# A gated output norm split differently over the engines, with its first weight products placed between the spreads

**Profile.** The page is one execution under the profiler, slowest core; times in us unless marked ns, Lnnn a source line. Parts: engine busy times, 40 slices in busy tenths (PEclk is TensorE's granted clock), DMA queues, the critical chain, the costliest instruction groups (busy, mean ns, idle before and its releaser), DMA issues. The chain is left out here.

```text
span 1518.1 us, 37276 instructions
## 1 busy us (share of the span) xinstructions
PE 1448.0 (95%) x13627; PEld 1264.0 (83%) x13627; DVE 920.8 (61%) x1797; ACT 795.8 (52%) x1607; POOL 336.8 (22%) x519
## 2 busy tenths in 40 slices
PE   8999999999999999799999999998999979999998
PEld 7999976677767766489999999996677769999997
DVE  5898554555465455664777753435677776777731
ACT  6767645666557556543544442324666654544531
POOL 2343044243454433410000000105233200000000
PEclk9999999999999999889999999998999999999999
DMA  7765363434543533535555666737566535555651
GB/s 204 243 193 169 96 126 64 101 76 104 104 121 71 109 71 84 131 98 139 151 154 138 173 155 121 231 125 241 177 189 204 167 115 149 139 153 151 176 135 35
DMA packets 288066, 211.98 MB, mean 140 GB/s; under 512 B 29813, under 2 KB 279701, under 8 KB 287586
## 3 DMA queue, kind: packets, MB, share of 16 engines
q1 hardware_dynamic: 278748, 179.05, 44.8%
q0 software_dynamic: 8880, 30.48, 7.1%
q10 hardware_dynamic: 340, 1.12, 0.2%
HBM read 187.76 MB, written 22.85 MB: 139 GB/s over the span
## 5 line engine op out<-in xcount | busy, mean ns | idle before, releaser
L689 PE MATMUL psum<-h_rounded,weights_low 128*128 128x320 f32 x1248 | 394.2, 316 | 2.2 <-DVE weights_low L665 2.2
L691 PE MATMUL psum<-h_rounded,weights_high 128*128 128x320 f32 x1248 | 387.9, 311 | 0.0
L690 PE MATMUL psum<-weighted_x_low,weights_high 128*128 128x320 f32 x864 | 267.4, 310 | 0.0
L689 PEld LDWEIGHTS psum<-h_rounded,weights_low 128*128 128x128 f32 x1248 | 235.4, 189 | 8.8 <-DVE weights_low L665 2.9
L691 PEld LDWEIGHTS psum<-h_rounded,weights_high 128*128 128x128 f32 x1248 | 235.6, 189 | 0.0
L665 DVE TENSOR_TENSOR weights_low<-sbuf_resident,weights_high 128x2048 fp32r<-128x2048 f32 x88 | 201.0, 2287 | 28.9 <-ACT weights_high L650 28.8
L650 ACT CAST weights_high<-sbuf_resident 128x2048 fp32r<-128x2048 f32 x89 | 168.1, 1892 | 95.1 <-PE psum L691 60.9
L1374 ACT COPY sbuf_resident<-psum 64x256 f32<-64x256 f32 x256 | 108.3, 423 | 129.7 <-PE psum L1311 127.4
L690 PEld LDWEIGHTS psum<-weighted_x_low,weights_high 128*128 128x128 f32 x864 | 166.0, 192 | 0.2
L757 POOL COPY sbuf_stages<-sbuf_stages 128x2 f32<-128x2 f32 (+1 forms) x76 | 35.5, 467 | 448.6 <-DVE sbuf_stages L2103 383.5
L749 ACT ACTIVATE sbuf_stages<-sbuf_stages,sbuf_resident 128x336 f32<-128x336 f32 (+1 forms) x76 | 44.1, 581 | 166.0 <-DVE sbuf_stages L2103 163.5
(11 more groups left out here) (499 smaller groups left out, 2964.8 us busy)
## 6 DMA issues: line engine op xcount, KB each, us to landing
sbuf_resident<-in_ffn_w_up_dram SPq DMA_DIRECT2D x88, 512.0 KB, 4.8
sbuf_resident<-in_gdn_w_in_dram SPq DMA_DIRECT2D x48, 512.0 KB, 4.9
sbuf_resident<-in_ffn_w_down_dram SPq DMA_DIRECT2D x32, 704.0 KB, 6.5
sbuf_resident<-in_cache_nsa_kv_dram SPq DMA_DIRECT2D x256, 64.0 KB
sbuf_stages<-in_state_gdn_s_dram POOLq DMA_DIRECT2D x16, 512.0 KB, 8.2
out_gdn_s_sample_dram<-sbuf_stages SPq DMA_DIRECT2D x16, 512.0 KB, 4.0
sbuf_resident<-in_gdn_w_out_dram SPq DMA_DIRECT2D x16, 512.0 KB, 5.6
sbuf_stages<-in_cache_nsa_kv_dram POOLq DMA_DIRECT2D x64, 128.0 KB, 3.1
```

Of the source, the lines that this page charges most:

```text
L689: pe.matmul(out, w_lo, x_hi_tile, start=first, stop=False)
L690: pe.matmul(out, w_hi, x_lo_tile, start=False, stop=False)
L691: return pe.matmul(out, w_hi, x_hi_tile, start=False, stop=last)
```

**Timings so far.**

| what | value |
|---|---|
| median of three runs | 1522.45 us (1520.68 to 1523.34) |
| the profiled execution, its own time | 1520.06 us |
| its span in the trace | 1518.1 us |
| TensorE busy | 1448.0 us, 95% of the span |
| VectorE, ScalarE, GpSimd busy | 61%, 52%, 22% |
| from 575 to 628 us (last core pair): TensorE busy, granted clock | 49.43 of 53 us, 1.00 |
| from 628 to 654 us (norm): TensorE busy, granted clock | 16.70 of 26 us, 0.67 |
| from 670 to 712 us (projection): TensorE busy, granted clock | 42.00 of 42 us, 1.00 |

**Task.**

```python
def rms_norm_times_gate_and_project(o, z, out_norm_w, w_out):   # cut from gdn_mixer
    o, s_new = chunk_gated_delta(q, k, v, g, beta, s0)          # o: tokens x 16 heads x 128
    o = rms_norm(o, out_norm_w) * jax.nn.silu(z.reshape(b, t, GDN_V_HEADS, GDN_DV))
    return o.reshape(b, t, GDN_V_DIM) @ w_out                   # 2048 -> 1024
```

**Patch.** GpSimd, while it goes through the core, multiplies the gate of the pair before by that pair's output, and squares the output in place; the last pair's gate and squares are left to VectorE and ScalarE after the core. The sums read the squares from `o_heads`. The weight `out_norm` is applied as a scalar in the multiply by the spread inverse. TensorE issues the products of the first output unit tile by tile between the spreads. All low parts of the 16 tiles move to VectorE, and GpSimd makes the weights' low parts of units 0 and 1. The load of output unit 0 is written at the end of the compression's queue program, ahead of a wait for the last compression product.

```diff
@@ sp_compress, after the last store_pair
+            sp.wait_ge(C["pe"].sem, c_count("pe", "t3", UNITS_CMP - 1))
+            load_out_weights(sp, 0)
             sp.wait_ge(C["pe"].sem, c_count("pe", "o", UNITS_CMP - 1))
+
+        def load_out_weights(sp, u):
+            w = UNITS["gdn_out"][0] + u
+            sp.wait_ge(unit_done, w - RING + 1)
+            for dst, src in single_source(ins["gdn_w_out"][0], VH)(u, slot(w)):
+                sp.dma_start(dst, src).then_inc(w_in[w % RING], 16)
@@ pool_core_pair, after low_part_of(5), low_part_of(6)
+            if not is_first:
+                heads = bass.ds(2 * i - 2, 2)
+                pool.tensor_tensor(z[:, heads, :], z[:, heads, :], o_heads[:, heads, :], ALU.mult)
+                pool.tensor_tensor(o_heads[:, heads, :], o_heads[:, heads, :], o_heads[:, heads, :], ALU.mult)
@@ act_gate_norm
-            for n, g in enumerate(ACT_PAIRS):
...
-                act.activation(squares[g], o_heads[:, 2 * g:2 * g + 2, :], ACT.Square).then_inc(S6["act"].sem, S6["act"].step(f"sq{g}"))
+            act.activation(last_squares, o_heads[:, VH - 2:VH, :], ACT.Square).then_inc(S6["act"].sem, S6["act"].step("squares"))
...
-                if j == 11:
+                if j == 2:
                     high_part(act, "gdn_out", 0, 1, VH, free=True)
@@ pe_gate_norm, after the sums and the wait for the inverse
+            for j in range(4):
+                spread(j)
+            w = UNITS["gdn_out"][0]
+            tile = single_tile(VH)
+            for k in range(VH):
+                if k + 4 < VH:
+                    pe.wait_ge(S6["dve"].sem, S6["dve"].count(f"out{k}"))
+                    spread(k + 4)
+                if k == 0:
+                    pe.wait_ge(lo_done, w + 1)
+                    pe.wait_ge(lane_free[1], free_count("gdn_out", 0, 0, 1))
+                pe.wait_ge(x_lo, SPLITS["gdn_out"][0] + k + 1)
+                last = three_products(pe, bank("gdn_out", 0, 1)[:, 0:T], tile(hi_ring[w % RING], k, 1), tile(ring_lo[w % RING], k, 1),
+                                      o_hi[:, k, :], o_lo[:, k, :], k == 0, k == VH - 1)
+            last.then_inc(unit_done, 1)
@@ pool_gate_norm
-            for g in POOL_PAIRS:
-                o = o_heads[:, 2 * g:2 * g + 2, :]
-                pool.tensor_tensor(squares[g], o, o, ALU.mult).then_inc(S6["pool"].sem, S6["pool"].step(f"sq{g}"))
             low_part(pool, "gdn_out", 0, VH)
-            for j in POOL_TILES:
-                pool.wait_ge(x_hi, SPLITS["gdn_out"][0] + j + 1)
-                pool.tensor_tensor(o_lo[:, j, :], z[:, j, :], o_hi[:, j, :], ALU.subtract).then_inc(S6["pool"].sem, S6["pool"].step(f"low{j}"))
+            low_part(pool, "gdn_out", 1, VH)
@@ dve_gate_norm
-            for g in range(3):
-                gated(g)
+            dve.tensor_tensor(z[:, VH - 2:VH, :], z[:, VH - 2:VH, :], o_heads[:, VH - 2:VH, :], ALU.mult).then_inc(dve_steps.sem, dve_steps.step("gated"))
...
-                dve.tensor_tensor(z[:, j, :], z[:, j, :], psum[:, SPREAD_BANKS[j % 4], 0:T], ALU.mult).then_inc(dve_steps.sem, dve_steps.step(f"out{j}"))
-                if j == 7:
-                    gated(3)
+                dve.scalar_tensor_tensor(out=z[:, j, :], in0=z[:, j, :], scalar=out_norm, in1=psum[:, SPREAD_BANKS[j % 4], 0:T],
+                                         op0=ALU.mult, op1=ALU.mult).then_inc(dve_steps.sem, dve_steps.step(f"out{j}"))
                 if j >= 2:
                     tile_low(j - 2)
...
-            low_part(dve, "gdn_out", 1, VH)
             low_part(dve, "gdn_out", 2, VH)
```

More of the change, by code:

```diff
@@ L701, in multiply_unit @@
                     if from_tile is not None and k >= from_tile and l == lanes[0]:
[L703 to L706, removed]
+                        pe.wait_ge(x_lo, SPLITS[name][0] + k + 1)
                     last = three_products(pe, bank(name, j, l)[:, 0:T], tile(hi, k, l), tile(lo, k, l), high(k), low(k),
@@ L1856, in build @@
         space.at = scratch
-        sq6 = [space.take(2, T) for _ in range(5)]
+        last_squares = space.take(2, T)
         inv16 = space.take(T)
@@ L1860, in build @@
         SPREAD_BANKS = (4, 5, 6, 7)
[L1861 to L1867, removed]
+        S6 = dict(pe=steps("gate_norm_pe", ["sums"] + [f"wide{j}" for j in range(VH)]),
+                  act=steps("gate_norm_act", ["squares", "root"]),
+                  dve=steps("gate_norm_dve", ["pick0", "pick1", "gated", "inv"] + [f"out{j}" for j in range(VH)]))
         o_hi = rounded("gated_high", o_heads)
@@ L1873, in act_gate_norm @@
         def act_gate_norm(act):
-            for n, g in enumerate(ACT_PAIRS):
-                if n >= 3:
-                    act.wait_ge(S6["pe"].sem, S6["pe"].count(f"sum{ACT_PAIRS[n - 3]}"))
-                act.activation(squares[g], o_heads[:, 2 * g:2 * g + 2, :], ACT.Square).then_inc(S6["act"].sem, S6["act"].step(f"sq{g}"))
-            act.wait_ge(S6["pe"].sem, S6["pe"].count("sum7"))
+            act.activation(last_squares, o_heads[:, VH - 2:VH, :], ACT.Square).then_inc(S6["act"].sem, S6["act"].step("squares"))
+            act.wait_ge(S6["pe"].sem, S6["pe"].count("sums"))
             act.activation(inv16, psum[:, 0, 0:T], ACT.Sqrt, bias=eps_col, scale=1.0 / DK).then_inc(S6["act"].sem, S6["act"].step("root"))
@@ L1892, in pe_gate_norm @@
             pe.wait_ge(S6["dve"].sem, S6["dve"].count("pick1"))
[L1893 to L1901, removed]
+            for j in range(VH):
+                if j == VH - 2:
+                    pe.wait_ge(S6["act"].sem, S6["act"].count("squares"))
+                rows = slice(32 * (j % 4), 32 * (j % 4) + 32)
+                last = pe.matmul(psum[rows, 0, 0:T], pick_rows[:, 3 - j // 4:35 - j // 4], o_heads[:, j, :] if j < VH - 2 else last_squares[:, j - VH + 2, :],
+                                 start=j < 4, stop=j >= VH - 4)
@@ L1902, in pe_gate_norm, with spread @@
+            last.then_inc(S6["pe"].sem, S6["pe"].step("sums"))
             pe.wait_ge(S6["dve"].sem, S6["dve"].count("inv"))
-            for j in range(VH):
+            def spread(j):
                 rows = slice(32 * (j % 4), 32 * (j % 4) + 32)
-                if j >= 4:
-                    pe.wait_ge(S6["dve"].sem, S6["dve"].count(f"out{j - 4}"))
                 pe.matmul(psum[:, SPREAD_BANKS[j % 4], 0:T], ident[rows, rows.start + j // 4:rows.start + j // 4 + 1].to_broadcast([32, P]), inv16[rows, :],
@@ L1930, in dve_gate_norm @@
             dve.memset(xpg[0][:, 0:GP], 0.0)
[L1932 to L1935, removed]
             def tile_low(j):
-                if j not in POOL_TILES:
-                    dve.wait_ge(x_hi, SPLITS["gdn_out"][0] + j + 1)
-                    dve.tensor_tensor(o_lo[:, j, :], z[:, j, :], o_hi[:, j, :], ALU.subtract).then_inc(x_lo, 1)
-            for g in range(3):
-                gated(g)
+                dve.wait_ge(x_hi, SPLITS["gdn_out"][0] + j + 1)
+                dve.tensor_tensor(o_lo[:, j, :], z[:, j, :], o_hi[:, j, :], ALU.subtract).then_inc(x_lo, 1)
+            dve.tensor_tensor(z[:, VH - 2:VH, :], z[:, VH - 2:VH, :], o_heads[:, VH - 2:VH, :], ALU.mult).then_inc(dve_steps.sem, dve_steps.step("gated"))
             dve.wait_ge(S6["act"].sem, S6["act"].count("root"))
@@ L1947, in dve_gate_norm @@
                 dve.wait_ge(S6["pe"].sem, S6["pe"].count(f"wide{j}"))
-                dve.tensor_tensor(z[:, j, :], z[:, j, :], psum[:, SPREAD_BANKS[j % 4], 0:T], ALU.mult).then_inc(dve_steps.sem, dve_steps.step(f"out{j}"))
-                if j == 7:
-                    gated(3)
+                if j == VH - 2:
+                    dve.wait_ge(dve_steps.sem, dve_steps.count("gated"))
+                dve.scalar_tensor_tensor(out=z[:, j, :], in0=z[:, j, :], scalar=out_norm, in1=psum[:, SPREAD_BANKS[j % 4], 0:T],
+                                         op0=ALU.mult, op1=ALU.mult).then_inc(dve_steps.sem, dve_steps.step(f"out{j}"))
                 if j >= 2:
@@ L1954, in dve_gate_norm @@
             tile_low(VH - 1)
-            dve.wait_ge(S6["pool"].sem, S6["pool"].count(f"low{POOL_TILES[-1]}"))
-            dve.memset(xpg[1][:, 0:GP], 0.0).then_inc(x_lo, len(POOL_TILES))
-            dve.wait_ge(lo_done, UNITS["gdn_out"][0] + 1)
-            low_part(dve, "gdn_out", 1, VH)
+            dve.memset(xpg[1][:, 0:GP], 0.0)
+            dve.wait_ge(lo_done, UNITS["gdn_out"][0] + 2)
             low_part(dve, "gdn_out", 2, VH)
@@ L1961, in dve_gate_norm, with pe_add @@
             norm_f0.dve_inverse(dve)
-        def pe_add(pe, name, high, low, kn, from_tile=None):
+        def pe_add(pe, name, high, low, kn, from_tile=None, from_unit=0):
             w0, n = UNITS[name]
             pe.wait_ge(x_lo, split_count(name) if from_tile is None else SPLITS[name][0] + from_tile)
-            with pe.Fori(0, n // 4) as i:
+            for u in range(from_unit, 4 * (from_unit > 0)):
+                multiply_unit(pe, name, 0, u, single_tile(kn), high, low, kn, lanes=(1,))
```

(6 more changed lines are left out.)

**Effect.** New time over old: 1.010, so slower.

The changed kernel takes 1536.08 us (median of six runs, 1531.83 to 1542.66); the kernel before, timed beside it, 1522.03 us. The ratio is 1.010, with a 95% interval of 1.0079 to 1.0122: 14 us slower. The profiled execution has a span of 1533.1 us, against 1518.1.

A forecast was written before the change was run, and what follows sets the result against it. The first output unit's end was taken as the bound, TensorE mostly waiting before it. Fourteen or so tiles from 648, plus last products, end at 660 to 661, about 2 us before 662.63: 1520.4 us, range 1516.8 to 1523.6.

The forecast's parts named there:

- The interleaving gives back about 2 us: First output unit: products between spreads, 0.8 to 0.9 us a tile, end it at 660 to 661, about 2 us sooner.
- The other side: First output unit: half clock, 1.3 us a tile, end near 666, 1526 us; chance of slower by over 0.2%: 0.19.
- The weights come no sooner: Norm: output weights' load still stands behind the last state stores in the sync queue; ScalarE idle until 637.75 for them.
- The earlier gating and squares: Before the norm's reciprocal: worth about 2.3 us, but run into the same wait for the output weights.
- The work that GpSimd takes on in the core: Core pairs: two 640-column products, about 2.5 us against 1.75 us idle; overrun falls before slack, put at nothing.
- GpSimd's second low part of weights: Before the first unit's tiles: making unit 1's low part can hold VectorE another 3.8 us, to about 648.
- Start of the first product: First output unit: tile 0 can begin at about 643.6, where products before began only at 653.60.

**Why the prediction was wrong.**

The main cause, shown: the matmul that spreads one head's inverse uses 32 of the array's 128 rows, and when single spreads are put between full-height products, TensorE needs 2.46 us for each of ten tiles, at half clock (granted clock 0.50) to the end of the first output unit. The norm and projection, from the first load of the output weights to the first load of the next projection's, took 74.9 us instead of 60.1. Putting the products between the spreads as the only change to the kernel before took 1535.62 us, about as much as the whole change (1536.08), with 73.0 us for norm and projection; the whole change with its spreads made over 128 rows took 1522.13 us, as much as the kernel before (1522.35 beside it), with 60.8 us for them.

Two costs lie in it, and the four durations of a tile that were measured part them. Those at full clock come from the changed kernel with 17 extra matmuls on TensorE ahead of its first tiles (32 rows) and from the one with spreads over 128 rows, once its clock had risen:

| one spread and three products | at half clock | at full clock |
|---|---|---|
| spread over 32 rows | 2.46 us | 1.37 us |
| spread over 128 rows | 1.87 us | 0.98 us |

Across a row is the clock: 1.1 us a tile with the 32-row spreads. Down a column is the gap around a 32-row spread, in which it overlaps with neither neighbour: 0.59 us a tile at half clock, 0.39 us at full. In the kernel before the gap hardly showed: the spreads followed each other, each in another group of 32 rows, and the first four took 1.45 us together at half clock.

The Trainium skill, in "TensorEngine Tiling (Array Packing)", section "Key Properties", says that going from one tiling mode of the array to another drains TensorE. The traces agree in what they show: the next product starts 1.37 us after a 32-row spread and 0.61 us after a 128-row spread, at the same clock, and before that product's weights no weights were loading for 0.86 us in the one case and for 0.20 us in the other.

Point by point:

- *The interleaving gives back about 2 us, since a tile costs VectorE's 0.8 to 0.9 us.* This is the step that failed. TensorE, not VectorE, set the pace, at 2.46 us a tile, with VectorE waiting 1.51 us in each for the spread; the first unit ended some 15 us later than before, counted from the weights' load, instead of 2 us sooner. The sum gave the spread no time on TensorE, which was taken to be mostly waiting from 628 us to the first unit's end at 662.63; the trace of before has it busy for 16.70 us of 628 to 654 and all of 654 to 662. A spread alone among products stood nowhere in that trace. Even with spreads over 128 rows the kernel only came back to the time before: no run showed the gain of 2 us.
- *The other side: the clock stays at half, a tile costs 1.3 us, 1526 us in all.* This was the rival, held to be the less likely. The clock did stay at half, but the tile was mis-sized, 2.46 us for 1.3: the gap was not in it, as a 32-row spread by itself held the next product back for 1.37 us. So the time came out 10 us above this rival's, too.
- *The weights come no sooner.* Right. ScalarE waited for them until 642.64, 9.0 us after the norm's first instruction, against 9.2 us before.
- *The earlier gating and squares are worth about 2.3 us before the reciprocal and run into that wait.* Right in the mechanism, a little small in the size: the reciprocal began 3.3 us after the stage's start instead of 6.5 us, and ScalarE's wait for the weights grew from 3.56 to 5.72 us.
- *The work that GpSimd takes on in the core costs nothing.* Right where it could be read: the two products took 2.8 us a pair (1.57 and 1.24), the estimate being 2.5 (the row it names, 3.79 us for twice 1,024 columns, gives 2.4), and the pairs after the fifth kept their 50.9 to 51.05 us within 0.05 us.
- *GpSimd's second low part of weights holds VectorE another 3.8 us.* Right: two of VectorE's low parts took 3.91 and 3.64 us in place of 0.48. The Trainium skill, in "SBUF — State Buffer", section "SBUF: two separate sides", tells of this as an exclusive lock that the two engines share; these durations agree with it. With all spreads first again the kernel still took 1528.0 us, and its norm and projection were 3.5 us longer than before, about this size; that this is the reason was not tried by itself.
- *Start of the first product.* Foreseen at 643.6; it came at 648.98, which is 643.9 once the 5 us of the core are taken off.

These 5 us, in the fifth core pair of the profiled execution (58.8 us against 53.7), are not shown to come from the change. In that pair TensorE waited 3.73 us for a transfer of cached rows, against 1.06 us, and the clock fell. But the kernel before with the interleaving alone, whose core is unchanged, shows it too: 3.33 us of waiting, and 57.9 us for the pair. In the six profiled executions the pair took 53.7 to 61.7 us, the kernel before having the shortest.

The 4.5 us that the profiled execution gains after the norm and projection may well belong to the change, and stay unexplained: from there to the end the changed kernel and its three variants took 821.5 to 825.1 us, the kernel before and the one with the interleaving alone 827.1 and 827.2. The attention stage in this stretch took 327.9 us before and 323.4 us after. So the agreement of 14.8 us in one stage with 14 us in the whole is in part luck, as two other differences nearly cancel.

**What to carry to other kernels.**

Before moving a small matmul between large ones, look at how many rows of the array each uses and what stands next to it: the price of 32-row matmuls in a run of their own (four in 1.45 us at half clock) says nothing of one alone among full-height products (1.37 us until the next product could start, at the same clock). If it must stand there, try it over all 128 rows, with zeros in the weights; it is the same number of passes, and here it gave back all 14 us. Where such matmuls follow each other, keep the 32 rows: five spreads over 128 rows in a run of their own took 4.65 us. And where a stage runs at half clock, work out each engine's time per step at that clock first, since the bound may pass from the vector engine to TensorE.

**What the runs showed of the hardware that was not expected.**

- The granted clock followed what TensorE was given and not only whether it had work: with TensorE busy in all of every window from 657 to 681 us, alternating 32-row spreads and products, it stayed at 0.50; after 17 extra full-height matmuls it began at full and fell back to 0.50 within the same alternation, in the profiled execution; with the spreads over 128 rows it rose within it, to 0.94 as the mean of the window from 657 to 665 us.
- Between full-height products a spread over 128 rows costs less than one over 32: at full clock the next product started 0.30 us after it (658.60 to 658.90) against 0.73 us (658.39 to 659.12). In a run of their own it costs more: five took 4.65 us at a mean granted clock of 0.63, and four over 32 rows, each in another group of rows, 1.45 us at 0.50.
- One stretch of the core, with a transfer of cached rows in it, varied by 5 us between executions of kernels with the same code up to there (56.8 to 61.7 us in four, 53.7 and 57.9 us in two others), so a difference of 5 us in a single trace does not show an effect of a change.
